# Gathering tokens for the experts: fp32 products replaced by two fp32r products, and the token rows turned one stage earlier

## The diff under test

The turning of `k.h` moves into the router, ahead of the turning of the weights on TensorE, into PSUM banks 4 to 7. ScalarE copies each half of it to `rows_high` (fp32r) ahead of the Exp, and VectorE subtracts that from the same banks to give `rows_low` before it waits for the Exp. In dispatch, `select` is fp32r, and each gather product is two fp32r products, of `rows_high` and of `rows_low`. TensorE turns `select_w` after the first of the two one-hot matrices is made, where it waited for both.

```diff
--- before.py
+++ after.py
@@ -2109,13 +2109,14 @@
         chosen = k.sb("token_chosen", [P, TT, NE], ctx=ctx)
         rank = k.sb("token_rank", [P, TT, NE], ctx=ctx)
         count = k.sb("expert_count", [P, 8], ctx=ctx)
-        select = k.sb("token_select", [P, TT, NE, P], ctx=ctx)
+        select = k.sb("token_select", [P, TT, NE, P], F32R, ctx=ctx)
         select_w = k.sb("token_select_weight", [P, TT, NE, P], ctx=ctx)
-        h_rows = k.sb("h_rows", [P, TT, D], ctx=ctx)
+        rows_high, rows_low = (k.sb(f"h_rows_{n}", [P, TT, D], F32R, ctx=ctx) for n in ("high", "low"))
         wr = k.sb("weights_turned", [NE, T], ctx=ctx)
         with k.stage("router") as st:
             block = st.block
-            scored, chain, apart, exped, weighed, turned, turned_out, spread, moved = st.signals(9)
+            scored, chain, apart, exped, weighed, turned, turned_out, spread, moved, rows_turned, rows_made, rows_split = st.signals(12)
+            h_rows = k.ps[:, 4:8, :].rearrange("p (i b) n -> p i (b n)", i=TT)
 
             @block.gpsimd
             def _(pool):
@@ -2137,11 +2138,16 @@
                         pe.matmul(o, k.h[:, c, i * P:(i + 1) * P], k.wrt[:, c, :], start=(c == 0), stop=False)
                     mm = pe.matmul(o, k.ones[0:1, :], k.rb[:], start=False, stop=True)
                 mm.then_inc(scored, 1)
+                for i in range(TT):
+                    for c in range(KC):
+                        mm = pe.transpose(h_rows[:, i, c * P:(c + 1) * P], k.h[:, c, i * P:(i + 1) * P], k.ident)
+                    mm.then_inc(rows_turned, 1)
                 pe.wait_ge(weighed, 1)
                 for i in range(TT):
                     mm = pe.transpose(k.ps[0:NE, 2, i * P:(i + 1) * P], wt[:, i, :], k.ident)
                 mm.then_inc(turned, 1)
                 pe.wait_ge(turned_out, 1)
+                pe.wait_ge(rows_split, TT)
                 for e in range(NE):
                     mm = pe.matmul(half(k.ps, 8 + e), k.ident[0:NE, e:e + 1].to_broadcast([NE, P]), wr[:], start=True, stop=True)
                 mm.then_inc(spread, 1)
@@ -2156,6 +2162,9 @@
                     link(dve.max_index(ix[:, i], top[:, i], lg[:, i]))
                 link(dve.tensor_copy(ixf[:], ix[:]))
                 dve.tensor_tensor(pr[:, :, 1], top[:, :, 1], top[:, :, 0], ALU.subtract).then_inc(apart, 1)
+                for i in range(TT):
+                    dve.wait_ge(rows_made, i + 1)
+                    dve.tensor_tensor(rows_low[:, i], h_rows[:, i], rows_high[:, i].bitcast(F32), ALU.subtract).then_inc(rows_split, 1)
                 dve.wait_ge(exped, 1)
                 link(dve.tensor_scalar(pr[:, :, 0], pr[:, :, 1], 1.0, None, ALU.add))
                 link(dve.reciprocal(pr[:, :, 0], pr[:, :, 0]))
@@ -2172,6 +2181,9 @@
 
             @block.scalar
             def _(act):
+                for i in range(TT):
+                    act.wait_ge(rows_turned, i + 1)
+                    act.activation(rows_high[:, i], h_rows[:, i], ACT.Copy).then_inc(rows_made, 1)
                 act.wait_ge(apart, 1)
                 act.activation(pr[:, :, 1], pr[:, :, 1], ACT.Exp).then_inc(exped, 1)
                 act.wait_ge(turned, 1)
@@ -2181,7 +2193,7 @@
 
         with k.stage("dispatch") as st:
             block = st.block
-            ranked, chain, selected, rows_turned, rows_moved, weights_turned, bank_free, filled, moved = st.signals(9)
+            ranked, chain, selected, weights_turned, bank_free, filled, moved = st.signals(7)
 
             @block.gpsimd
             def _(pool):
@@ -2195,16 +2207,12 @@
                 pe.matmul(k.ps[:, 0, NE:2 * NE], k.msk_lt, chosen[:, 1], start=False, stop=True)
                 pe.matmul(k.ps[:, 0, 2 * NE:3 * NE], k.ones, chosen[:, 0], start=True, stop=False)
                 pe.matmul(k.ps[:, 0, 2 * NE:3 * NE], k.ones, chosen[:, 1], start=False, stop=True).then_inc(ranked, 1)
-                for i in range(TT):
-                    for c in range(KC):
-                        mm = pe.transpose(k.ps[:, 1 + 2 * i + c // 4, (c % 4) * P:(c % 4 + 1) * P], k.h[:, c, i * P:(i + 1) * P], k.ident)
-                mm.then_inc(rows_turned, 1)
-                pe.wait_ge(selected, 2)
-                pe.wait_ge(rows_moved, 1)
+                pe.wait_ge(selected, 1)
                 for e in range(NE):
                     for i in range(TT):
                         mm = pe.transpose(half(k.ps, 2 + e)[:, i * P:(i + 1) * P], select_w[:, i, e], k.ident)
                 mm.then_inc(weights_turned, 1)
+                pe.wait_ge(selected, 2)
                 for c in range(KC):
                     b = 6 if c % 2 == 0 else 2
                     if c == 1:
@@ -2212,10 +2220,11 @@
                     if c > 1:
                         pe.wait_ge(moved, c - 1)
                     for half_e in range(2):
-                        for i in range(TT):
-                            mm = pe.matmul(k.ps[:, b + half_e, :], h_rows[:, i, c * P:(c + 1) * P],
-                                           select[:, i, 4 * half_e:4 * half_e + 4].rearrange("p e s -> p (e s)"),
-                                           start=(i == 0), stop=(i == TT - 1))
+                        for n, rows in enumerate((rows_high, rows_low)):
+                            for i in range(TT):
+                                mm = pe.matmul(k.ps[:, b + half_e, :], rows[:, i, c * P:(c + 1) * P],
+                                               select[:, i, 4 * half_e:4 * half_e + 4].rearrange("p e s -> p (e s)"),
+                                               start=(n == 0 and i == 0), stop=(n == 1 and i == TT - 1))
                     mm.then_inc(filled, 1)
 
             @block.vector
@@ -2233,9 +2242,6 @@
 
             @block.scalar
             def _(act):
-                act.wait_ge(rows_turned, 1)
-                act.activation(h_rows[:].rearrange("p i d -> p (i d)"), k.ps[:, 1:5, :].rearrange("p b n -> p (b n)"),
-                               ACT.Copy).then_inc(rows_moved, 1)
                 act.wait_ge(weights_turned, 1)
                 act.activation(scatter[:], place_rows(k.ps, P)[:, 2:10], ACT.Copy).then_inc(bank_free, 1)
                 for c in range(KC):
```

## The computation

```python
def moe_swiglu(h, router_w, router_b, w1, w3, w2):
    hf = h.reshape(T, D)                                  # 256 x 1024
    logits = hf @ router_w + router_b                     # 8 experts
    top_logit, top_idx = lax.top_k(logits, 2)
    top_w = jax.nn.softmax(top_logit, axis=-1)
    # tokens are grouped by expert; each group is padded to blocks of 128 rows
    xb = h_pad[toks]                                      # the gather
    y = (jax.nn.silu(xb @ w1[e]) * (xb @ w3[e])) @ w2[e]
    out = segment_sum(y * row_w, row_tok)                 # back to the tokens
```

## Where the time went without the edit

| what | value |
|---|---|
| median of 3 runs | 3886.69 us (3882.48 to 3887.02) |
| profiled execution, its own time | 3885.37 us |
| span of the profile | 3883.6 us |
| busy PE, DVE, ACT | 91%, 65%, 49% of the span |
| router: first matmul to the end of its last copy | 1264.3 to 1286.6 us |
| dispatch: first matmul to the end of its last copy | 1286.9 to 1330.6 us |
| moe: first matmul | 1339.8 us |
| fp32r matmuls of 128x512 in moe, from start to start | 0.43 us from 1339.8 to 1342.5 us, 0.23 us from 1343.5 us on |
| ScalarE copy of 128x1024 out of PSUM (L2244) | 1.02 us |
| ScalarE table load at the start of the router (L2176) | 1.28 us |

### Its profile

One profiled execution on the slowest core, in us unless ns is written; L12 is line 12 of the kernel. 1 busy time (PEld: TensorE's weight loads), 2 busy tenths in 40 slices (PEclk: granted clock), 3 DMA queues, 4 the chain that ended last, 5 costly groups with the idle time before them and its releaser, 6 DMA issues. The chain is left out here.

```text
span 3883.6 us, 55109 instructions
## 1 busy us (share of the span) xinstructions
PE 3519.4 (91%) x21873; PEld 3100.0 (80%) x21873; DVE 2527.0 (65%) x3060; ACT 1897.1 (49%) x2038; POOL 56.0 (1%) x36
## 2 busy tenths in 40 slices
PE   4998889989797799999999996798588999999999
PEld 4978779989687487777877776797377999977887
DVE  6747456478455388888888873453564688495665
ACT  2534434354333376766767652353253444464554
POOL 0000000000000000000000000000000000000000
PEclk9999889989898799999999997899799899999999
DMA  6730336458011299999999972353022455503554
GB/s 222 252 133 6 109 142 237 164 192 307 5 66 44 109 357 359 363 360 364 365 361 362 360 272 98 112 193 109 7 87 98 162 184 180 183 17 126 193 194 157
DMA packets 296870, 739.08 MB, mean 190 GB/s; under 512 B 17449, under 2 KB 17904, under 8 KB 291312
## 3 DMA queue, kind: packets, MB, share of 16 engines
q1 hardware_dynamic: 296688, 736.60, 53.6%
HBM read 735.50 MB, written 1.05 MB: 190 GB/s over the span
## 5 line engine op out<-in xcount | busy, mean ns | idle before, releaser
L2064 DVE TENSOR_TENSOR weight_ring_low<-weight_ring,weights_high 128x2048 fp32r<-128x2048 f32 x336 | 773.7, 2345 | 149.7 <-ACT weights_high L2010 149.7
L2010 ACT ACTIVATE weights_high<-weight_ring 128x2048 fp32r<-128x2048 f32 x336 | 618.6, 1907 | 7.9 <-DMA weight_ring<-in_moe_w 7.7
L378 PE MATMUL psum_all<-h_high_projections,high_projections 128*128 128x256 f32 x1536 | 439.6, 286 | 25.4 <-DVE h_low_projections L313 25.4
L378 PE MATMUL psum_all<-h_low_projections,high_projections 128*128 128x256 f32 x1536 | 435.7, 284 | 0.0
L378 PE MATMUL psum_all<-h_high_projections,weight_ring_low 128*128 128x256 f32 x1536 | 431.6, 281 | 0.0
L1952 PE MATMUL psum_all<-weights_high,expert_in_turn_high 128*128 128x512 f32 x896 | 359.6, 401 | 18.0 <-DVE weight_ring_low L2064 11.8
L1952 PE MATMUL psum_all<-weights_high,expert_in_turn_low 128*128 128x512 f32 x896 | 356.9, 398 | 0.0
L1952 PE MATMUL psum_all<-weight_ring_low,expert_in_turn_high 128*128 128x512 f32 x896 | 352.1, 393 | 0.0
L378 PEld LDWEIGHTS psum_all<-h_high_projections,high_projections 128*128 128x128 f32 x1536 | 291.6, 190 | 29.8 <-DVE h_low_projections L313 29.7
L2952 PE MATMUL psum_all<-peer_h_high,expert_rows_high 128*128 128x256 f32 x1024 | 291.0, 284 | 5.0 <-DVE expert_rows_low L3000 5.0
L378 PEld LDWEIGHTS psum_all<-h_high_projections,weight_ring_low 128*128 128x128 f32 x1536 | 295.5, 192 | 0.0
(11 more groups left out here) (619 smaller groups left out, 7962.9 us busy)
## 6 DMA issues: line engine op xcount, KB each, us to landing
weight_ring<-in_moe_w SPq DMA_DIRECT2D x336, 1024.0 KB, 5.1
weight_ring<-in_w_in SPq DMA_DIRECT2D x48, 2048.0 KB, 8.6
expert_rows<-in_peer_down SPq DMA_DIRECT2D x128, 512.0 KB, 3.2
expert_rows<-in_peer_up SPq DMA_DIRECT2D x128, 512.0 KB, 3.2
weight_ring<-in_ffn_halves SPq DMA_DIRECT2D x42, 1024.0 KB, 6.3
branch_out<-in_ada_w SPq DMA_DIRECT2D x64, 512.0 KB, 9.8
weight_ring<-in_w_out SPq DMA_DIRECT2D x6, 2048.0 KB, 8.3
weight_ring<-in_ada_w SPq DMA_DIRECT2D x4, 2048.0 KB, 11.6
```

Source lines behind the costliest of these rows:

```text
L378: mm = pe.matmul(half(k.ps, 4 * (g % R) + j), w[:, c, j * P:(j + 1) * P], x[:, c], start=(c == 0 and n == 0), stop=(c == KC - 1 and n == 2))
L2010: act.activation(high[:, q, h * HALF:(h + 1) * HALF], k.ring[:, q, h * HALF:(h + 1) * HALF], ACT.Copy).then_inc(high_made[q], 1)
L2064: dve.tensor_tensor(k.low[:, q, part], k.ring[:, q, part], high[:, q, part].bitcast(F32), ALU.subtract).then_inc(low_made[q], 1)
```

## Timing with the edit

New time over old: 0.9958, so close to no change.

| kernel | median us | lowest to highest | runs |
|---|---|---|---|
| after the change | 3866.58 | 3864.95 to 3874.04 | 5 |
| before | 3886.69 | 3880.05 to 3887.31 | 5 |

The ratio over all these runs is 0.9958, with a 95% interval of 0.9944 to 0.9972; the two medians alone give 0.9948. So the change makes the kernel faster, by 10.9 to 21.8 us of 3886.69; the medians are 20.1 us apart. The profiled execution after has a span of 3869.6 us, 14.0 us less than the 3883.6 us of before.

The account below looks back on a forecast made before the run. The prediction took three engines working as one chain up to moe as the bound, with TensorE pacing the gather. Its terms, -13.1 - 3.4 + 4.5 = -12.0 us, less half a microsecond kept, gave 3875 us, range 3869 to 3881 us.

Parts of the forecast that it names:

- Twice as many products, in half the time: Gather in dispatch: 64 fp32r products 0.23 us apart take about 14.8 us instead of 27.96 us, 13.1 us less.
- The start of the gather: Dispatch: select_w is turned once the first one-hot matrix is done, so the gather starts at about 1298.1, 3.4 us earlier.
- the rows' own turning: Dispatch: the 3.41 us of turning the rows was hidden behind VectorE, so its removal gives nothing.
- The router's price: Router: turning, ScalarE copy and VectorE subtraction precede the Exp, table load beside the subtraction; softmax and all behind 4.5 us later.
- The strongest way to the other side: Gather: TensorE stays at the lower clock, 0.43 us per product, 27.5 us in all; kernel time 3888 us.
- The sum of the stretch: Router and dispatch together: -13.1 - 3.4 + 4.5 = -12.0 us.
- the half microsecond kept for the lower clock: Gather: half a microsecond of the gain held back for the first products at the lower clock.
- the last one: Whole kernel: time saved on the chain moves the kernel's end, giving 3875 us, range 3869 to 3881 us.

## Review

### Why the prediction was right, and where it missed

**The main cause.** The gather that puts each token into its experts' places is a product with a one-hot matrix, and it set the pace of its part of the kernel: ScalarE only copied out each finished block and then waited for the next. As 32 float32 products it took 27.96 us; as 64 fp32r products of the same shape the engine is busy with it for 15.3 us. From its first matmul to the first of the next stage were 38.23 us before and 25.31 us after: 12.9 us less. With only the gather put back to float32, and the moves of the change kept, the kernel took 3883.72 us against 3880.74 us of the kernel before on that chip, and its trace gave the 12.9 us back (13.2 us). The rest of the change is two moves that nearly cancel, 4.37 us lost in the router and 3.48 us won by an earlier start of the gather.

**Twice as many products, in half the time.** The prediction took the pace of fp32r products of the same shape from the next stage, 0.23 us, and said 13.1 us less. Measured: 0.227 us each, against 0.86 us for a float32 product (3.43 us for the four of a block), and 12.9 us less. In the Trainium skill, page FP8 and Floating Point Precision, section TensorE Precision Notes: true FP32 takes four passes through the array. The traces agree: 0.86 over 0.227 is 3.8. If an fp32r product is one such pass, which this ratio suggests and no run shows by itself, the halving is two passes, for the high and the low part, against four.

**The start of the gather.** The prediction said 3.4 us earlier within dispatch, because TensorE turns the weights' matrix while VectorE still makes the other. Measured 3.48 us; with TensorE again waiting for both one-hot matrices, and nothing else altered, the gather started 3.3 us later and the stretch was 3.39 us longer. Its time, by the ratios, was 10 to 12 us longer than the changed kernel's, and where the rest of that comes from stays open. The prediction also said that the rows' own turning was hidden in dispatch, so that taking it away from there gives nothing. In the same run, which has no such turning in dispatch, TensorE came to the weights' matrix 11.25 us after dispatch's first matmul, against 11.26 us before: it gave nothing.

**The router's price.** The prediction said 4.5 us, because the Exp comes behind the turning, the copies and a table load. Measured 4.37 us. Its account put the VectorE subtraction ahead of the Exp as what ends last, with the table load beside it. That path was wrong by a little: the Exp doesn't wait for VectorE, and a run without any subtraction had it at the same 14.08 us after the router's first matmul. What it waits for is TensorE's turning, until 11.75 us, then the second copy and the load, 2.33 us. The subtraction is close behind as a rival path: it ends at 1276.96, and the softmax, which waits for the Exp, begins on VectorE at 1277.25, so without the load no more than 0.3 us of its 1.28 us would be won. With the Exp put ahead of the copies, and the subtractions behind the token weights, the load went back to the idle start of the stage, and the stretch fell from 63.48 to 60.16 us. The Trainium skill, page ScalarE: Activation LUTs, section What ACT_TABLE_LOAD costs, gives a load 1283 ns and a drain of about 1380 ns with it. The load is 1.28 us here too; of the drain this stage shows nothing, since the load begins 0.02 us after the copy ends and the Exp follows it at once, and the measurement decides.

**The strongest way to the other side didn't happen.** The prediction feared that shorter products would leave TensorE at its lower clock, 0.43 us each, for a time of 3888 us (by its own figures nearer 3887 us, as its gather of 27.5 us would still be 0.5 us shorter than 27.96 us). The granted clock was 0.50 while TensorE turned the weights and for the first 1.0 us of the gather, and then 1.00 to its end. The short time at the lower clock cost about half a microsecond, as reserved; in a repeat of the same kernel the granted clock was 1.00 from the first product on, and the copies of the gathered tokens ended 0.45 us earlier (54.03 instead of 54.48 us after the router's first matmul).

**What missed.** The sum of the stretch was -12.0 us, or -11.5 us with the half microsecond kept for the lower clock, and the trace gave -12.03 us. That the sum without the reserve fits to 0.03 us is in part luck. The slower first products did cost 0.45 us, moe began 0.21 us sooner behind the last copy than before, and two slips in the prediction's arithmetic (1301.6 less 1298.1 is 3.5 and not 3.4; 1272.4 + 3.6 + 1.1 + 1.3 is 1278.4 and not 1278.5) each made its gain 0.1 us too small. The first median was 3866.58 us against 3875 us forecast, 2.4 us below the range of 3869 to 3881 us. The step that failed is the last one, from the stretch of about 64 us to the median of the whole kernel: it took the median before, of three runs, as firm, and gave the range a width of only 6 us to each side. Repeated, the same changed kernel took 3870.87 us against 3884.79 us, 13.9 us less, inside the range. Seven traces of kernels that share all the code outside the stretch, the one of before among them, show how far that goes: the part behind moe took 1517.2 to 1524.8 us, moe 1019.5 to 1021.9 us, and the router began at 1262.4 to 1266.1 us. The kernel before alone took 3874.67 to 3891.09 us in 26 runs, and its medians in the three groups of runs were 3886.69, 3880.74 and 3884.79 us. The 8 us by which the difference of the first two medians exceeded that of the traces lie within that wander. Both intervals of the ratio, 0.9944 to 0.9972 and 0.9952 to 0.9979, hold the 0.9969 that -12.03 us would give. What makes the wander wasn't tried.

### What to carry to other kernels

Where a product with a matrix of zeros and ones must keep float32 values, give it the values as a rounded part and a rest: two fp32r products took 0.45 us where one float32 product took 0.86 us, and the one-hot side was given no second part. How near the sum of the two parts comes to the float32 value was not measured here. Splitting costs a copy and a subtraction; put them where their engines are idle, and look at what else stands in those queues: two copies ahead of an Exp, the second waiting for TensorE, held back the Exp and its table load and cost 4.4 us, where the load otherwise falls into the idle start of the stage. When a change is worth a few tenths of a per cent, read it from the stretch of the trace between two fixed instructions, which repeated within 0.3 us, and not from one pair of medians, which moved by 6 us.

### What the runs showed of the hardware

- The table load of ScalarE moves with the order of the queue. With the Exp as the stage's first activation it ran at the stage's start, before the Exp's own wait; with a copy first it ran only behind the copies, for 1.28 us right before the Exp. Without the subtractions all of it lay on the path to the softmax; with them the second subtraction ended only 0.3 us before the softmax began.
- VectorE wrote the one-hot matrix as fp32r in 4.18 us, and as float32 in 4.21 us before and in 4.18 us with the gather put back: the rounding cost nothing.
- The clock did not rise at the same place in like runs. After the change, and with the wait for both one-hot matrices put back, TensorE got 0.50 for the first 1.0 us of the gather (first two products 1.18 and 1.20 us); with the Exp ahead of the copies, with the turning back in dispatch, and in a repeat of the changed kernel it got 1.00 from the first product on.
- The span of one and the same kernel wanders by over 5 us: 3869.6 and 3875.2 us in two profiled runs, with the altered stretch at 63.48 and 63.26 us.
